# Down projections of a two-layer trunk as seven half-size products, with weight sums made on the chip

### What is the reference?

```python
def swiglu(h, wg, wu, wd):                 # wg, wu: 1024 x 2816;  wd: 2816 x 1024
    return (jax.nn.silu(h @ wg) * (h @ wu)) @ wd

h = x                                      # (4, 8192, 1024)
for layer in range(2):
    h = h + mixer(layer, rmsnorm(h, norm_mix_g[layer]))
    hn = rmsnorm(h, norm_ffn_g[layer])
    h = h + swiglu(hn, ffn_w_gate[layer], ffn_w_up[layer], ffn_w_down[layer])
return rmsnorm(h, final_norm_g)
```

### What was edited?

Both sides of the down projection are cut in half: the activations into a11, a12 (positions 0 to 255, feature chunks 0 to 10 and 11 to 21) and a21, a22 (positions 256 to 511), the weights into b11, b12, b21, b22 (feature chunks by output columns). Instead of eight products of such halves there are seven, of sums of halves: s1 = a21 + a22, s3 = a11 - a21, s2 = s1 - a11, s4 = a12 - s2 on the activations, and t1 = b12 - b11, t3 = b22 - b12, t2 = b22 - t1, t4 = b21 - t2 on the weights. VectorE makes the sums s1 to s4 for every tile. It makes the weight sums once per layer, during an up projection, from extra loads of the down weights (units "quad"); ScalarE's queue stores them in DRAM, and later tiles stream seven weight blocks of 11 chunks (77 chunks in place of 44; units "st"). Layer 0 uses it from tile 2 on (6 tiles), layer 1 from tile 1 on (7 tiles). The order of blocks in the norms that follow becomes 2, 3, 0, 1.

```diff
+KH = FC // 2
+PRODUCTS = ("a11", "a12", "s3", "a22", "s2", "s1", "s4")
+STREAM = {"b11": 0, "b21": KH, "t3": 2 * KH, "t4": 3 * KH, "t2": 4 * KH, "t1": 5 * KH, "b22": 6 * KH}
+QUAD_SUM = {3: 0, 7: 2, 11: 4, 15: 6, 19: 8, 21: 10}
+QUAD_STORE = {4: 0, 8: 2, 12: 4, 16: 6, 20: 8}
+def seven(lead, t):
+    return t >= 2 - lead
+def quads_in(lead, t):
+    return {(1, 0): 0, (0, 2): 1}.get((lead, t))
...
     # weight_order
-    def down(lead, half):
+    def down(lead, t, half):
+        if seven(lead, t):
+            return [("st", lead, a, b) for a, b in ST_PARTS[lead] if (a >= 4 * KH) == half]
         return [("down", lead, half, a, b) for a, b in KPARTS]
...
     # TensorE
+        def ffn_down_seven(lead, t):
+            parts, opened = ST_PARTS[lead], []
+            ps, mine = {}, []
+            for n, name in enumerate(PRODUCTS):
+                if n < 3:
+                    for g in range(2):
+                        group = ("sa", "sb", "sf")[n], lead, t, g
+                        ps[n, g] = take(group)
+                        if n != 1:
+                            mine.append(bank_of[group])
+                            held.add(bank_of[group])
+                for g in range(2):
+                    if n in (3, 4, 5, 6):
+                        w.wait_ge(S.resid, ("st", lead, t, (2, 0, 4, 5)[n - 3], g))
+                        ps[n, g] = ps[2 if n == 3 else 0, g]
+                if name[0] == "s":
+                    w.wait_ge(S.ssum, (lead, t, name))
+                for gs in ((0, 1),) if n < 6 else ((0,), (1,)):
+                    for k in range(KH):
...
+                        w.wait_ge(*loaded(pos))
+                        if n < 2:
+                            w.wait_ge(*made(lead, t, n * KH + k))
+                        for g in gs:
+                            rows_ = actT[:, k + (KH if name in ("a12", "a22", "s4") else 0),
+                                         cols(g + (2 if name in ("s3", "a22") else 0))]
+                            if name == "s1":
+                                rows_ = s1_of(lead)[:, k, g * 128:(g + 1) * 128]
+                            i = e.matmul(ps[n, g][:], rows_, view[:, at_entry - parts[j][0], :],
+                                         start=n < 3 and k == 0, stop=k == KH - 1, skip_group_check=n > 2)
+                            if k == KH - 1:
+                                i.then_inc(*S.ps.up(("st", lead, t, n, g)))
...
+                yield n
+            held.difference_update(mine)
+        def quad(lead, k):
+            pos, _ = use()
+            release(S.tsum, (pos, "t4"))
...
-                for part in ffn_down(0, i + 1, 0):
-                    pass
-                if i:
-                    ln_sums(i)
-                for part in ffn_down(0, i + 1, 1):
-                    if i == 0 and part == 0:
-                        ln_sums(i)
+                if seven(0, i + 1):
+                    for n in ffn_down_seven(0, i + 1):
+                        if n == 0:
+                            ln_sums(i)
...
+                if seven(1, i):
+                    for n in ffn_down_seven(1, i):
+                        if n == 0:
+                            pooling()
+                        if n == 3:
+                            two = [use(), use()]
+                            for b in out_even(i + 2, two):
+                                pass
...
     # VectorE
+        def quad_sums(lead, k):
+            pos = quad_pos[lead, k]
+            b11, b12, b21, b22 = (unit_views(pos)[0][:, q, :, :].rearrange("p k n -> p (k n)") for q in range(4))
+            w.wait_ge(*loaded(pos))
+            e.tensor_tensor(out=b11, in0=b12, in1=b11, op=ALU.subtract).then_inc(*S.tsum.up((pos, "t1")))
+            w.wait_ge(S.tsum, (pos, "t1"))
+            e.tensor_tensor(out=b12, in0=b22, in1=b12, op=ALU.subtract).then_inc(*S.tsum.up((pos, "t3")))
...
+        def act_sum(lead, t, name):
+            a11, a12, a21, a22, s1 = half_act(0, 0), half_act(1, 0), half_act(0, 1), half_act(1, 1), s1_of(lead)
+            if name == "s1":
+                w.wait_ge(*(S.act, (lead, t, FC - 1, esegs(t)[-1] if lead == 0 else (0, T))))
+                i = e.tensor_tensor(out=s1, in0=a21, in1=a22, op=ALU.add)
...
+        def add_product(lead, t, n, g):
+            group = ("sa", "sb", "sf", "sf", "sa", "sa", "sa")[n], lead, t, g
+            b, half = ((g, 0), (g, 0), (g + 2, 1), (g + 2, 0), (g + 2, 0), (g + 2, 1), (g, 1))[n]
+            rows = h_of(t, b)[:, half * 512:(half + 1) * 512]
+            w.wait_ge(S.ps, ("st", lead, t, n, g))
...
+            e.tensor_tensor(out=rows, in0=bank(group)[:], in1=rows, op=ALU.add).then_inc(*S.resid.up(("st", lead, t, n, g)))
...
+        def down_seven(lead, t, first=True, ln=None):
+            def some(n):
+                for _ in range(n if ln is not None else 0):
+                    next(ln, None)
+            if first:
+                act_sum(lead, t, "s1")
+                act_sum(lead, t, "s3")
+                add_products(lead, t, 0)
+                act_sum(lead, t, "s2")
+                some(3)
+                add_products(lead, t, 1)
+                act_sum(lead, t, "s4")
+                add_products(lead, t, 2)
+                some(3)
+                add_products(lead, t, 3)
+                some(2)
+            else:
+                add_products(lead, t, 4)
+                some(2)
+                add_products(lead, t, 5)
+                some(2)
...
             for fc in ffn_up(1, i, split=split):
-                pump(3 if i + 2 < nt else 4)
+                pump(2 if quads is not None else 3 if i + 2 < nt else 4)
+                if quads is not None and fc in QUAD_SUM:
+                    quad_sums(quads, QUAD_SUM[fc])
```

More of the change, by code:

```diff
@@ L40, in weight_units, with border @@
         out += [("down", lead, half, k0, k1) for half in range(2) for k0, k1 in KPARTS]
+        out += [("quad", lead, k, min(k + 2, KH)) for k in range(0, KH, 2)]
     return out
+def seven(lead, t):
+    return t >= 2 - lead
+def border(t, gi):
+    return (2, 3, 0, 1) if gi in (2, 4) and seven(gi // 4, t) else tuple(range(NB))
 UNITS = weight_units()
@@ L48, in unit_size @@
 def unit_size(u):
-    return (u[4] - u[3]) * 512 if u[0] == "down" else SLOT
+    if u[0] == "down":
+        return (u[4] - u[3]) * 512
+    if u[0] == "st":
+        return (u[3] - u[2]) * 512
+    if u[0] == "quad":
+        return (u[3] - u[2]) * 2048
+    return SLOT
 def weight_order(nt):
@@ L112, in keep_use @@
         return 1 + at % 2
-    if u[0] == "down" and u[1] == 0:
-        return int(u[2] == 0 and u[3] > 0)
+    if u[0] == "down":
+        return int(u[1] == 0 and (u[2], u[3]) != (0, 0))
     if u[0] == "gu" and u[1] == 0:
@@ L317, in build @@
     S.resid = signal("residual")
+    S.tsum = signal("weight_sums")
+    S.ssum = signal("act_sums")
     S.carry = signal("conv_carried")
@@ L403, in fresh_rows, with half_act, s1_of @@
             return S.x[8 if b == H else (t % 3) * NB + b], (t, b)
+        if gi in (2, 4) and seven(gi // 4, t):
+            return S.resid, ("st", gi // 4, t, 6 if b < 2 else 5, b % 2)
         return S.resid, (("o0", t, b, 1), ("dn", 0, t, 1, b), ("o1", t, b, 1), ("dn", 1, t, 1, b))[gi - 1]
+    def half_act(i, j):
+        return actT[:, i * KH:(i + 1) * KH, 32 + j * 256:288 + j * 256]
+    def s1_of(lead):
+        flat = hB[:].rearrange("p k t -> p (k t)")[:, 4096 - KH * 256:4096] if lead else \
+            mixE[:].rearrange("p k t -> p (k t)")[:, 0:KH * 256]
+        return flat.rearrange("p (k t) -> p k t", t=256)
     lent_pos = {s: [p for p in range(len(units)) if slots[p] == s] for s in LENT}
@@ L765, in pe_program @@
                 in_even(i + 2)
[L766 to L781, removed]
-                        ln_sums(i + 1)
[L783 to L787, removed]
+                if seven(1, i):
[5 more added lines that the diff above has]
+                            for b in out_even(i + 2, two):
+                                pass
+                            release(S.ps, ("o0", i + 2, NB - 1, 1), 2)
+                        if not by_dma(nt, i + 2, 1):
+                            for b in {4: (0, 1), 5: (2, 3)}.get(n, ()):
+                                tr(i + 2, 1, b)
+                else:
+                    for part in ffn_down(1, i, 0):
+                        if part == 0:
+                            pooling()
+                    two = [use(), use()]
+                    for b in out_even(i + 2, two):
+                        pass
+                    release(S.ps, ("o0", i + 2, NB - 1, 1), 2)
+                    for part in ffn_down(1, i, 1):
+                        if not by_dma(nt, i + 2, 1):
+                            for b in {0: (0,), 1: (1, 2, 3)}.get(part, ()):
+                                tr(i + 2, 1, b)
+            else:
+                for n in ffn_down_seven(1, i):
+                    if i + 1 < nt and n == 0:
+                        ln_sums(i + 1)
```

(65 more changed lines are left out.)

241 lines of the change are left out of this document (168 added, 73 removed).

### Where does the old version spend its time?

One profiled execution on the slowest core, in us unless ns is written; L12 is line 12 of the kernel. 1 busy time (PEld: TensorE's weight loads), 2 busy tenths in 40 slices (PEclk: granted clock), 3 DMA queues, 4 the chain that ended last, 5 costly groups with the idle time before them and its releaser, 6 DMA issues.

```text
span 2637.2 us, 38044 instructions; the slowest of 8 cores (2627.9 to 2637.2 us)
## 1 busy us (share of the span) xinstructions
PE 2567.2 (97%) x13030; PEld 1229.1 (47%) x13030; DVE 1587.9 (60%) x2382; ACT 684.2 (26%) x1179; POOL 337.0 (13%) x548
## 2 busy tenths in 40 slices
PE   6999989899999999999999999999999999999998
PEld 3585534344444444444444444444444444444443
DVE  5523977745478463784638736487356855379722
ACT  4522114222142221322222222322113222131221
POOL 3101012111111011101111100200101001010100
PEclk9999999999999999999999999999999999999999
DMA  9899997996478764844546554564647646463442
GB/s 209 177 205 190 233 214 177 205 216 217 150 214 223 199 221 155 253 171 152 205 168 223 180 180 167 177 224 173 193 170 198 201 159 217 152 207 127 140 184 102
DMA packets 151724, 496.17 MB, mean 188 GB/s; under 512 B 85200, under 2 KB 85584, under 8 KB 108400
## 3 DMA queue, kind: packets, MB, share of 16 engines
q1 hardware_dynamic: 136848, 406.90, 45.8%
q0 software_dynamic: 14688, 86.83, 18.6%
HBM read 482.98 MB, written 63.96 MB: 207 GB/s over the span
## 4 chain that ended last, share of the span: by engine, by line
PE 90%; DMA 6%; DVE 1%; issue 1%; POOL 1%; ACT 0%; SPq 0%; DVEq 0%; POOLq 0%; ACTq 0%
PE ps L452 55%; PE ps L616 20%; PE ps L460 12%; DMA sb_wr<-w_units 3%; DMA kept<-sb_wr 3%; PE ps L642 1%; PE ps L444 1%; DMA kept<-sb_h 1%; DVE sb_h L1120 0%; PE ps L504 0%; DMA sb_h<-x 0%; PE ps L488 0%; POOL sb_rsd L1404 0%; PE ps L466 0%; DVE sb_Fall L1239 0%
## 5 line engine op out<-in xcount | busy, mean ns | idle before, releaser
L452 PE MATMUL ps<-sb_hA,sb_wr 128*128 128x512 bf16 (+1 forms) x4160 | 834.8, 362 | 0.8 <-DVE sb_h L1120 0.8
L452 PE MATMUL ps<-sb_hB,sb_wr 128*128 128x512 bf16 (+1 forms) x3200 | 692.2, 378 | 12.6 <-DMA sb_wr<-w_units 8.8
L1170 DVE SCALAR_TENSOR_TENSOR sb_acc<-sb_hc,sb_cw,sb_acc 128x512 f32<-128x512 bf16 x960 | 671.8, 756 | 0.0
L452 PEld LDWEIGHTS ps<-sb_hA,sb_wr 128*128 128x128 bf16 x4160 | 406.3, 98 | 420.0 <-issue 2.7
L616 PE MATMUL ps<-sb_wr,sb_actT 128*128 128x512 bf16 x2612 | 572.2, 380 | 3.4 <-DVE sb_h L1120 3.4
L452 PEld LDWEIGHTS ps<-sb_hB,sb_wr 128*128 128x128 bf16 x3200 | 311.4, 98 | 384.9 <-issue 19.0
L1133 DVE TENSOR_TENSOR sb_actT<-ps,sb_Fall 128x512 bf16<-128x512 f32 (+2 forms) x376 | 247.5, 659 | 342.0 <-PE ps L452 326.6
L888 ACT ACTIVATE sb_Fall<-ps 128x512 f32<-128x512 f32 (+2 forms) x376 | 214.3, 572 | 879.1 <-PE ps L452 665.6
L1120 DVE TENSOR_TENSOR sb_h<-ps,sb_h 128x512 f32<-128x512 f32 x256 | 163.8, 686 | 415.7 <-PE ps L616 342.9
L616 PEld LDWEIGHTS ps<-sb_wr,sb_actT 128*128 128x128 bf16 x2612 | 254.2, 98 | 310.5 <-issue 9.2
L802 ACT ACTIVATE sb_hnt<-sb_h 128x1024 bf16<-128x1024 f32 x161 | 169.0, 1052 | 343.2 <-DVE sb_h L1120 335.2
(11 more groups left out here) (119 smaller groups left out, 1125.0 us busy)
## 6 DMA issues: line engine op xcount, KB each, us to landing
sb_wr<-kept SPq DMA_DIRECT2D x240, 1024.0 KB, 6.0
sb_wr<-w_units POOLq DMA_DIRECT2D x53, 1024.0 KB, 16.3
sb_wr<-kept SPq DMA_DIRECT2D x52, 896.0 KB, 4.7
kept<-sb_wr SPq DMA_DIRECT2D x36, 1024.0 KB, 16.3
sb_g<-grow SPq DMA_DIRECT2D x38, 512.0 KB, 9.6
sb_h<-x SPq DMA_DIRECT2D x33, 512.0 KB, 11.9
out<-sb_h POOLq DMA_DIRECT2D x28, 512.0 KB, 3.5
sb_wr<-w_units POOLq DMA_DIRECT2D x10, 896.0 KB, 13.5
```

What stands on the lines that cost most here:

```text
L452: i = e.matmul(p[:, 0:n], view[:, k, oc * 128:(oc + 1) * 128], src[:, k, seg[0]:seg[1]], start=k == 0, stop=k == KC - 1)
L1170: e.scalar_tensor_tensor(out=acc[:, c, :], in0=src, scalar=col, in1=acc[:, c, :], op0=ALU.mult, op1=ALU.add).then_inc(*S.tap.up((t, c, j)))
```

### How fast was the old version?

| what | value |
|---|---|
| time, median of the runs | 2643.14 us |
| time, lowest run | 2642.45 us |
| span of the profiled execution (its slowest core) | 2637.2 us |
| spans of the 8 cores | 2627.9 to 2637.2 us |
| TensorE matmuls, busy | 2567.2 us, 97% of the span, 13,030 matmuls |
| VectorE, busy | 1587.9 us, 60% |
| ScalarE / GpSimd, busy | 684.2 us, 26% / 337.0 us, 13% |
| TensorE's share of the chain that ended last | 90% |
| DMA | 496.17 MB, mean 188 GB/s |
| granted clock of TensorE, mean of the cores | 0.994 to 0.996 |

### What was expected?

The prediction took TensorE to bound the kernel, in the down projections too. Its terms, -69 + 57 + 13 + 6 + 17 + 7 = +31 us, gave about 2675 us, range 2635 to 2725.

### Did it help?

New time over old: 1.073, so slower.

With seven products the kernel takes 7.3% longer: ratio 1.073, 95% interval 1.064 to 1.082, against 2643 us before.

The account below looks back on a forecast made before the run.

Parts of the forecast that it names:

- no change: Whole kernel: about 2675 us, within 2% of the time before, chance 0.65.
- The making of the sums: Up projections: 88 VectorE sums of 512 elements and 12 more weight loads put 17 us on the path.
- The saving: Thirteen down projections: 22 fewer matmuls each, 62 us in all, plus some 7 us of gaps; 69 us saved.
- The 7 us of gaps between halves: Thirteen down projections: TensorE's idle gaps between the two halves, 0.57 us in the profiled one, go away.
- Bank waits: Products a22, s1, s4: TensorE waits for VectorE's additions of both banks, 1.45 us three times per tile, 57 us.
- LayerNorm sums: Layer-0 down projections: GpSimd delivers the sums about 2.2 us after the first product ends, six times, 13 us.
- VectorE's four activation sums: Down projections: sums of 2,816 elements queue among the additions, at most 3.8 us each; 6 us lost in all.
- The clock: TensorE: the prediction had no term for matmuls at a lower clock.
- The weight stream: Down projections: weight traffic grows from 44 to 77 chunks; with several loads in flight, 7 us charged.
- the slower case: Changed projections: full 3.8 us sums and starving loads cost another 4 to 5 us each, 2730 us; slower 0.29.

### Why was the prediction wrong?

The prediction was 2675 us (2635 to 2725), no change. Measured were 2821 us in the two fastest runs and a ratio of 1.073, 7.3% slower. The main cause is the making of the weight sums on the chip: the stretch with the two up projections in which it happens grew by 95 us, from 309.0 to 403.7 us, and with the making alone left out the kernel took 2726 us, ratio 1.033.

- **The making of the sums, forecast 17 us, measured 95 us: the step that failed.** The prediction counted VectorE's 88 sums of 512 elements and twelve more loads of 1 MB, and put 17 us of them on the path without working that share out. In the trace TensorE loses nearly all of the 95 us to waits for weights (83 us in that stretch, 8 us before) and to matmuls at a lower clock (16 us). In the kernel before, the DMA engines were already busy for 79% and then 90% of the first 246 us of that stretch, with weights still being cast for the first time and stored. Twelve more casting loads and 11.5 MB of stores were put there. With the extra loads taken in bf16, without a cast, the stretch fell by 29 us, with the stores left out by 48 us, with all of the making left out by 91 us. Both shares go through the ring of five slots: a slot whose sums are being stored is held, and GpSimd's queue, which also makes the norms, stood behind it for up to 28 us. How much of the cost is DMA time and how much the held slots stays open. VectorE's sums took 31 us in all (0.69 us for 1,024 bf16 elements) and stayed when the cast or the stores were left out, so the 29 and the 48 us are not theirs; no run left them out alone. The prediction charged the busiest place with an average price.
- **The saving, forecast 69 us.** 62 us are the 286 matmuls. The 7 us of gaps between halves were counted for thirteen projections; before the change TensorE had them in the six of layer 0 alone, 3.4 us.
- **Bank waits, forecast 57 us, measured 52.8 us in 39 waits.** The prediction had TensorE wait three times per projection until VectorE has added two banks. The mechanism and size were right. With a bank pair for each product the time fell by 40 us, and the waits for weights grew by 13 us.
- **LayerNorm sums, forecast 13 us, measured 59 us of waits.** The forecast was for the six projections of layer 0, where the sums come too late for the first product. That step was right, but 38 us were measured there: it took GpSimd's 1.27 us per operation from a trace in which VectorE made no sums beside it. Beside VectorE's bf16 sums of two SBUF operands three of the five operations took 2.6 us. The Trainium skill, "SBUF — State Buffer", section "Who interferes with whom", says that a VectorE instruction with two SBUF inputs contends with a GpSimd instruction that reads SBUF; this trace agrees, 1.27 against 2.65 us, and on VectorE's side 1.62 us for a sum with GpSimd at rest against 2.05 and 2.50 us beside it. And it left out the layer-1 projection that carries the convolution's last norm, 20 us, where the sums wait for 23 taps on VectorE. Moving the sums later took the wait away but won only 10 to 17 us, within the noise, because VectorE was behind too.
- **VectorE's four activation sums, forecast 6 us.** The trace shows no wait of TensorE for one of them in the changed kernel; what they cost is the slower GpSimd just told.
- **The clock, forecast nothing, measured 33 us.** The prediction counted waits as lost time only. After a standstill of about 5 us TensorE's granted clock was 0.50 and eleven matmuls came every 0.43 us; after waits of 1.3 to 1.6 us it stayed at 1.00. The Trainium skill, "TensorE: Matmul & The Clock Gate", section "Back-to-back issue gap", gives N / 1.2 ns for the lower clock, an estimate of 427 ns for 512 columns; the trace agrees with 0.43 us. Over the whole kernel busy time is 33 us above what the smaller number of matmuls should take; 16 us of that lie in the stretch that makes the sums and are part of its 95 us.
- **The weight stream, forecast 7 us.** Inside the seven products TensorE waited 0.3 us for streamed weights in all, so the slower case that the prediction named (loads that starve these products, 2730 us) is not what happened. Behind them it was mostly hidden under the other waits (a tile in the steady part lost 13 us in all: bank waits, LayerNorm sums, the clock, and some 3 us for weights). With the making, the early LayerNorm sums and the bank waits removed together the kernel took 2637 us, ratio 0.998: not 62 us below the kernel before but level with it. There the loads that come late cost TensorE some 5 us of waits per tile and, after each, matmuls at half speed. By the trace they come late because SyncE's transposes hold them up for 11 us; no run moved the transposes, so this is not shown.

The forecast also priced its terms one by one and summed them. Here the sum is no guide: taking away the making, the LayerNorm wait and the bank waits returned 95, some 13 and 40 us one at a time, and 184 us together.

### What carries over to other kernels?

A one-time preparation on the chip has to be priced where it is put: here the stretch already had its DMA engines 90% busy and a small ring of buffers, and loads and stores that were charged with 17 us cost 95 us, with a queue that stopped behind each held buffer. Fewer products of the same operands also means that each weight block is used for fewer matmuls: the ring then covers half the time (3.5 us for a slot in place of 7.0), and a hold-up of the loading queue that was hidden can come out. A saving of 5 us per stage is gone with one standstill of 5 us, and the matmuls behind it, at half the clock, cost another 2.3 us.

### What did the runs show of the hardware?

- GpSimd's 512-element float32 operations went from 1.27 to 2.6 us, and VectorE's 2,816-element bf16 sum from 1.62 to 2.05 and 2.50 us, when the two ran side by side. Where VectorE's sum started 0.15 us ahead of GpSimd's operation it took 1.61 us and GpSimd's 2.58 us.
- VectorE's bf16 sums of two SBUF operands took 0.69 us for 1,024 elements and 1.6 us for 2,816 (0.57 to 0.67 ns an element against 1.35), about half of the float32 price per element. The Trainium skill, "VectorE: DVE Perf Modes", section "The perf-mode tier table", gives `tensor_tensor` twice the rate in bf16; the trace agrees.
- After standstills of TensorE of 4.3 to 5.4 us the granted clock was 0.50 for some 4 us (eight to eleven matmuls of 512 columns); after the single waits of 1.3 to 1.6 us for additions in the changed kernel it was 1.00. In between it went either way: in the 4 us after standstills of 2.3 and 2.8 us in the changed kernel the mean granted clock was 0.60 and 0.65, after one of 3.4 us it was 1.00.
